# Fixing the expert of block 0 and loading its weights during the projection stage

**Trace summary.** The page is one execution under the profiler, slowest core; times in us unless marked ns, Lnnn a source line. Parts: engine busy times, 40 slices in busy tenths (PEclk is TensorE's granted clock), DMA queues, the critical chain, the costliest instruction groups (busy, mean ns, idle before and its releaser), DMA issues. The chain is left out here.

```text
span 1524.4 us, 21333 instructions
## 1 busy us (share of the span) xinstructions
PE 1263.7 (83%) x6616; PEld 945.0 (62%) x6616; DVE 929.7 (61%) x1324; ACT 747.4 (49%) x1241; POOL 354.5 (23%) x336
## 2 busy tenths in 40 slices
PE   7798798968999988787886689925799999999930
PEld 1576466856666666544444478824688888888820
DVE  0827876245555555587877446565543468789727
ACT  0425562145666655778788411113432347678613
POOL 0320402012100000255546623401111111121105
PEclk9899799989999999899999799965899999999975
DMA  8410111060000000042310052216473779899924
GB/s 353 137 50 35 49 56 59 25 208 15 15 8 10 1 8 9 1 156 89 120 63 1 4 184 110 98 41 272 157 232 95 230 247 338 317 350 396 313 53 195
DMA packets 68694, 194.34 MB, mean 127 GB/s; under 512 B 26352, under 2 KB 29424, under 8 KB 56464
## 3 DMA queue, kind: packets, MB, share of 16 engines
q1 hardware_dynamic: 62112, 169.77, 29.6%
q0 software_dynamic: 6512, 23.66, 6.5%
HBM read 163.05 MB, written 30.36 MB: 127 GB/s over the span
## 5 line engine op out<-in xcount | busy, mean ns | idle before, releaser
L983 DVE TENSOR_REDUCE NB<-ps 128x1 f32<-128x1280 f32 x128 | 190.6, 1489 | 79.5 <-PE ps L1109 54.1
L1128 PE MATMUL ps<-ident,EX 128*128 128x128 f32 x960 | 142.3, 282 | 25.3 <-ACT wt L901 9.2
L1580 DVE TENSOR_TENSOR wlo<-wraw,whi 128x1024 fp32r<-128x1024 f32 x112 | 133.4, 1226 | 22.7 <-ACT whi L1680 16.8
L1814 PE MATMUL ps<-whi,xTh 128*128 128x512 f32 x352 | 140.6, 399 | 4.8 <-DVE xTl L1744 4.8
L1128 PEld LDWEIGHTS ps<-ident,EX 128*128 128x128 f32 x960 | 110.4, 144 | 54.9 <-issue 31.0
L1680 ACT ACTIVATE whi<-wraw 128x1024 fp32r<-128x1024 f32 x112 | 118.0, 1061 | 42.7 <-PE ps L1814 30.2
L1814 PE MATMUL ps<-whi,xTl 128*128 128x512 f32 x352 | 138.4, 393 | 0.0
L1814 PE MATMUL ps<-wlo,xTh 128*128 128x512 f32 x352 | 138.4, 393 | 0.0
L885 ACT ACTIVATE EX<-ps,NB 128x1024 f32<-128x1024 f32 x96 | 107.0, 1115 | 1.1
L481 PE MATMUL ps<-whi,xhi 128*128 128x512 f32 (+1 forms) x224 | 91.2, 407 | 12.3 <-POOL wlo L244 12.3
L244 POOL TENSOR_TENSOR wlo<-wraw,whi 128x512 fp32r<-128x512 f32 x32 | 49.7, 1577 | 209.7 <-ACT whi L256 209.7
(11 more groups left out here) (282 smaller groups left out, 2845.6 us busy)
## 6 DMA issues: line engine op xcount, KB each, us to landing
wraw<-in_wexp SPq DMA_DIRECT2D x84, 1024.0 KB, 9.5
wraw<-in_w_in SPq DMA_DIRECT2D x32, 256.0 KB, 3.9
row_h<-in_ada_w SPq DMA_DIRECT2D x4, 2048.0 KB, 8.8
row_l<-in_ada_w SPq DMA_DIRECT2D x4, 2048.0 KB, 9.6
adar<-in_ada_w SPq DMA_DIRECT2D x2, 3072.0 KB, 18.2
xraw<-in_xT SPq DMA_DIRECT2D x4, 1280.0 KB, 21.1
row_l<-in_w_out SPq DMA_DIRECT2D x2, 2048.0 KB, 13.2
xt<-in_x SPq DMA_DIRECT2D x8, 512.0 KB, 3.5
```

What stands on the lines that cost most here:

```text
L983: dve.tensor_reduce(NB[:, t % 4:t % 4 + 1], flat[:, T:2 * T] if t % 2 else flat[:, 0:T], AX.X, ALU.max, negate=True).then_inc(a2["mx_d"], 1)
L1128: mm = pe.transpose(ps[:, bank(slot), b * 256 + a * P:b * 256 + (a + 1) * P], EX[:, (2 * n + a) % 4, kt * P:(kt + 1) * P], ident[:, :])
L1580: eng.tensor_tensor(wlo4[:, u, :], wraw4[:, u, :], whi4[:, u, :].bitcast(F32), ALU.subtract).then_inc(a4[name], 1)
L1814: mm = pe.matmul(dst, x, y[:, u, cols], start=first and j == 0, stop=last and j == 2)
```

**Starting point.**

| | before |
|---|---|
| median of three runs, us | 1526.74 |
| profiled execution, us | 1526.27 |
| its span, us | 1524.4 |
| PE busy | 1263.7 us, 83% |
| DVE busy | 929.7 us, 61% |
| ACT busy | 747.4 us, 49% |
| expert weights loaded | 84 transfers of 1024 KB |
| DMA over the span | 194.34 MB, 127 GB/s |

**Computes.**

```python
# token mixer -> out_l @ w_out -> x = layer_norm(ALPHA*x + g1*y); h = x*(1+sc2) + sh2
experts, gates = route(h, router_w, router_b)          # 2 of 16 experts for each of 1024 tokens
counts = jnp.bincount(flat_e, length=16)
padded = (counts + 127) // 128 * 128                   # blocks of 128 rows, sorted by expert
blk_expert = jnp.clip(jnp.searchsorted(jnp.cumsum(padded), jnp.arange(n_blk)*128, side='right'), 0, 15)
def expert_block(args):
    xb, e = args                                       # xb: 128 gathered rows of h
    return (silu(xb @ w_gate[e]) * (xb @ w_up[e])) @ w_down[e]
# rows times their gate are added back at their tokens; then x = layer_norm(ALPHA*x + g2*f)
```

**Modification.** The number of blocks of expert 0 is raised to at least one, so that block 0 always belongs to expert 0; with no token for it the block holds padding. The weights of expert 0 are then loaded in stage 3, without reading the table. `wraw4` is laid out anew, at the low end of the memory, over `mrow`, `V`, `DVt`, `ya` and what follows them. Units 4 to 11 are loaded once the last projection is done (ahead of the last tile's stores in SyncE's order), units 0 to 3 after the last store of h. The loads at the start of stage 4 are gone.

```diff
+        pw4 = ExitStack()
+        wraw4 = sb("wraw4", [P, NUNIT, D], F32, pw4)
+        pw4.close()
         pm3 = ExitStack()
         mrow = sb("mrow", [P, 3, D], F32, pm3)
...
+            def first_expert(p):
+
+                sp.dma_start(wraw4[:, 2 * p:2 * p + 2, :], A["wexp"][0:1, :, 2 * p:2 * p + 2, :].rearrange("o p u n -> p (o u) n")).then_inc(raw4[f"raw{p}"], 16)
...
+                if t == ST - 1:
+                    sp.wait_ge(a3["y_mm"], ST)
+                    for p in range(2, NUNIT // 2):
+                        first_expert(p)
                 sp.wait_ge(a3["x1_done"], t + 1)
                 sp.dma_start(x1_dram[t * P:(t + 1) * P, :], x1[:, t % 2, :]).then_inc(a3[f"x1_out{t % 2}"], 16)
                 sp.wait_ge(a3["h_done"], t + 1)
                 sp.dma_start(h_dram[t * P:(t + 1) * P, :], hh[:, t % 2, :]).then_inc(a3[f"h_out{t % 2}"], 16)
+            for p in range(2):
+                first_expert(p)
             sp.wait_ge(a3["pad_out"], 32)
...
             ch.link(dve.tensor_reduce(rt[:, 10, 16:32], ecmp[:, 0:E * 8].rearrange("p (e j) -> p e j", j=8), AX.X, ALU.add))
+            ch.link(dve.tensor_scalar(rt[:, 10, 16:17], rt[:, 10, 16:17], 1.0, None, ALU.max))
...
-        wraw4 = sb("wraw4", [P, NUNIT, D], F32, p4)
+        sb("wraw4_room", [P, NUNIT, D], F32, p4)
...
-            e0 = expert(sp, 0)
-            for p in range(NUNIT // 2):
-                load(e0, p)
```

More of the change, by code:

```diff
@@ L1224, in build @@
             "sm_ex", "mask_d", "cnt_mm", "z_in", "pos_d", "tokb_d", "gateb_d", "slot_mm")}
+        raw4 = {f"raw{p}": sem(f"raw{p}") for p in range(NUNIT // 2)}
         block = blk.enter_context(nc.Block())
@@ L1545, in build @@
         a4 = {n: sem(n) for n in (
-            *(f"raw{p}" for p in range(NUNIT // 2)), "c4_in", "ln2_in", "up_hi", "up_lo", "up_used",
+            "c4_in", "ln2_in", "up_hi", "up_lo", "up_used",
             "down_hi", "down_lo", "down_used", "xg_in", "ix_d", "sx_d", "turn_mm", "turn_hi", "turn_lo",
             "silu_d", "mul_d", "y_ev4", "y_free")}
+        a4.update(raw4)
         block = blk.enter_context(nc.Block())
```

**After the run.** Change in run time: -0.4%.

The changed kernel takes 1520.12 us (median of ten runs, 1517.23 to 1523.65), the kernel before 1525.68 us (ten runs, 1523.97 to 1530.14). The ratio is 0.996 with a 95% interval of 0.9949 to 0.9972, which is 4.3 to 7.8 us of 1525.68: faster by some 0.4%, which is small but clear of the noise.

A forecast was written before the change was run, and what follows sets the result against it. The filled expert stage was taken as bound by TensorE, with the gain in filling the pipeline: some 8 us won, less 0.2 us for the added router step. It predicted 1518 us, range 1511 to 1527.

The forecast's parts named there:

- a filled pipeline would gain nothing: Expert stage once filled: TensorE bounds it at 17.7 us a block, so an earlier transfer there gains nothing.
- the loads fit under the router's chain: Ahead of the expert stage: DMA is nearly idle, 0.12 of its share, so block 0's 6 MB fit there.
- the added VectorE step: Router's chain, ahead of the expert stage: one more step costs 0.2 us of the gain.
- block 1's loads would be issued some 5 us earlier and leave VectorE as the limit: Start of expert stage: block 1's loads go out some 5 us earlier with nothing ahead, so VectorE itself is the limit.
- the gather would take 5.5 us in place of 9.5: Block 0's gather, sharing queues only with two small loads: 5.5 us instead of 9.5, first product near 1052.5.
- VectorE's chain would take 18.4 us: After the low part of block 0's rows: 15 units at 1.23 us each, 18.4 us, ending near 1071.
- some 8 us in the stage: Start of expert stage: VectorE's point moves from about 1079 to near 1071, some 8 us won; later blocks shift by it.
- a shorter wait may keep TensorE's clock up: Start of expert stage: a shorter wait of TensorE may also keep its clock up; no size given.
- expert 0 might have no token: Block 0 of the expert stage: a whole padding block would be computed, 17.7 us more, time about 1536 us.

**Why the prediction was right, and where its terms were off.**

**Main cause.** The change is faster because the first 6 MB of weights no longer stand in line ahead of block 1's weights at the start of the expert stage. Before, block 1's first weights came 28.4 us into the stage; VectorE stood idle for 4.36 us, then made eight low parts, then the product that block 0's hidden rows need, and TensorE waited 9.2 us for it. Before, block 1's first load was issued 9.6 us into the stage and took 18.8 us to land; after, it was issued at 5.1 us and took 6.6. Most of its earlier arrival is thus the shorter line (12.2 us) and the rest the earlier issue (4.5 us). Now block 1's weights are there before they can be split, VectorE goes from one low part to the next, and the hidden rows are turned 32.2 us into the stage in place of 40.0. With block 1's loads held back to about their old time, and the rest of the change kept, the kernel took 1.0016 times the time before (1.0003 to 1.0029): the gain was gone. With block 0's loads left where they were and only two small loads (1.5 MB) moved behind block 1's, the kernel without the change took 0.9969 of its time (0.9953 to 0.9985).

**That a filled pipeline would gain nothing.** Right: the row transposes keep their 17.7 us a block before and after, and the shift at the hidden rows, 7.8 us, is still 7.7 us at the last of them.

**That the loads fit under the router's chain.** Right: the DMA share between 985 and 1030 us rose from 0.12 to 0.49, and from the start of the last tile's VectorE work to the start of the expert stage it is 47.07 us against 46.89 (993.05 to 1040.12, 992.56 to 1039.45). The difference of 0.18 us is the added VectorE step, forecast at 0.2; with expert 0 fixed and the loads left in the expert stage, the stretch was 47.08 us.

**That block 1's loads would be issued some 5 us earlier and leave VectorE as the limit.** Right: they were issued 4.5 us earlier in the stage, and VectorE had no idle time ahead of block 1's low parts, where it had 4.36 us before.

**That the gather would take 5.5 us in place of 9.5.** The direction was right, the size was not: 7.1 us. The two small loads (1.5 MB), the only traffic left beside it, were priced too low. They were issued up to 1.1 us before the gather and held it for 2.5 us: with them moved behind block 1's loads the gather took 4.6 us, and the hidden rows came 2.5 us earlier. The Trainium skill (DMA: Bandwidth & Descriptors, Queues, rings and completion order) says that a DMA engine takes turns between the queues that have work, a packet at a time; the traces agree in so far as the gather, in a queue of its own, took longer the more was under way in SyncE's queue, but did not stay behind all of it: 9.5 us beside six loads of weights, of which the first was issued 0.13 us ahead of it and the last came only 11 us after its rows; 7.1 us with the two small loads; and 4.6 us with none.

**That VectorE's chain would take 18.4 us.** It took 17.0, from the end of the low part of block 0's rows to VectorE's product for the hidden rows (1054.6 to 1071.6), as back-to-back low parts start every 1.14 us (17.0 over 15) and not every 1.23. The two errors, 1.6 us too little for the gather and 1.4 us too much for the chain, nearly cancelled, and that was luck: the gain was forecast as some 8 us in the stage less 0.2 ahead of it, and the trace has 7.76 less 0.18.

**That a shorter wait may keep TensorE's clock up.** It did not pay. The busy time by stretch during TensorE's wait for the hidden rows (its length; busy time of PE, PEld, DVE, ACT and POOL; granted clock, DMA share, GB/s), before and after:

```profile
1070.30:1079.40 9.10, 0.00 (x0) 0.00 (x0) 8.74 (x9) 7.40 (x8) 2.33 (x2) 0.69 0.71 252
1069.60:1072.30 2.70, 0.00 (x0) 0.00 (x0) 2.70 (x4) 1.63 (x3) 2.01 (x1) 1.00 1.01 428
```

The granted clock was 1.00 in the wait after and 0.69 in the one before, but from the hidden rows to the next rows being turned it was 14.0 us after and 13.9 before. After the change the clock fell behind the wait: a matmul of 512 columns took 0.44 us at 1074.12 and 0.63 us from 1074.36 to 1076.92.

**The time itself.** 1518 was forecast and 1520.12 measured, with a gain of 8.7 us against one of 5.6 in the medians. The forecast started from a median of 1526.74; over ten runs the kernel before had 1525.68, 1.1 us less. The terms of the sum, 8 less 0.2, give 1518.9; nothing was worked out for the 0.9 us from there to 1518, and the one term left without a size, TensorE's clock, brought nothing. The other 2 us, between the 7.6 us that the trace shows and the 5.6 of the medians, lie within what the stages ahead scatter: the last tile's VectorE work began between 990.30 and 994.20 us in the six profiled executions, and as far apart (993.05, 994.20 and 990.30) in the changed kernel and its two variants, which are the same up to that point. The measured interval of 4.3 to 7.8 us holds the 7.6.

**That expert 0 might have no token.** It has some: 84 loads and 352 products of each kind, as before.

**What to carry to other kernels.**

When a stage begins with a burst of loads, look for who stands in line behind it: here the worth of an early load of 6 MB was not that its own data came sooner, but that the next block's weights no longer queued behind it and a small gather no longer ran beside it. Before rebuilding the memory layout for such a prefetch, try moving the loads that nobody needs yet behind the ones that are waited for; here that alone gave 4.4 us in the trace, where the prefetch gave 7.8, and on top of the prefetch another 2.5 in the trace, which the times alone do not show. Follow the chain past the transfer: the wait of TensorE was for VectorE, and VectorE's program order put block 1's weights ahead of block 0's product. What another order would give was not run.

**What the runs showed that was not expected.**

Nearly half of the earlier start of TensorE's products was lost to its clock. Before, the first product began at 1056.47, 17.0 us into the stage, and the granted clock was 0.50 (1.2 GHz) for 3.58 us more; after, it began at 1054.72, 14.6 us into the stage and so 2.4 us earlier, and the clock stayed at 0.50 for 5.9 us. In both TensorE had turned block 0's rows and then waited 4.45 us. The busy time by stretch (its length; busy time of PE, PEld, DVE, ACT and POOL; granted clock, DMA share, GB/s), first of the kernel before:

```profile
1056.47:1060.05 3.58, 3.58 (x8) 2.81 (x9) 3.58 (x4) 2.60 (x3) 0.00 (x0) 0.50 0.99 411
```

and of the kernel after:

```profile
1054.72:1060.60 5.88, 5.88 (x14) 4.64 (x15) 5.88 (x6) 5.42 (x7) 0.00 (x0) 0.50 0.68 238
1060.80:1068.50 7.70, 7.70 (x35) 6.32 (x34) 7.70 (x8) 5.88 (x6) 0.00 (x0) 1.00 0.47 164
```

The next rows were turned at 1068.51 against 1069.18, which is 28.4 against 29.7 us into the stage: 1.3 us earlier, so 1.1 of the 2.4 us were lost. It cost nothing here, because VectorE's chain ended last.

Reading the expert's number from the table put the first loads 1.0 us into the stage; with the number fixed they went out at its start.
